# Ring places, query order and the first routing step of a product-key expert kernel

**Profile.** The page is one execution under the profiler, slowest core; times in us unless marked ns, Lnnn a source line. Parts: engine busy times, 40 slices in busy tenths (PEclk is TensorE's granted clock), DMA queues, the critical chain, the costliest instruction groups (busy, mean ns, idle before and its releaser), DMA issues.

```text
span 336.0 us, 5475 instructions; the slowest of 8 cores (333.4 to 336.0 us)
## 1 busy us (share of the span) xinstructions
PE 221.4 (66%) x2198; PEld 136.6 (41%) x2198; DVE 180.0 (54%) x451; ACT 107.6 (32%) x292; POOL 86.8 (26%) x77
## 2 busy tenths in 40 slices
PE   7999989999999999974455923384242332433223
PEld 7999337867768787551012600061000000100001
DVE  2769975635330275539944398344975434443440
ACT  4766436322120141242721313422134122512123
POOL 0000000101000024508474052525335554361000
PEclk9999999998888888876565665567555555555555
DMA  6999999999999719999999999999999999999980
GB/s 181 321 320 343 342 296 334 338 331 339 313 330 336 239 63 288 318 340 340 339 348 330 345 338 347 340 297 345 336 340 348 343 336 343 338 346 333 324 260 19
DMA packets 21170, 104.25 MB, mean 310 GB/s; under 512 B 2488, under 2 KB 3640, under 8 KB 13208
## 3 DMA queue, kind: packets, MB, share of 16 engines
q0 software_dynamic: 9504, 67.11, 58.9%
q1 hardware_dynamic: 11496, 36.77, 33.4%
q10 hardware_dynamic: 144, 0.01, 0.0%
HBM read 103.63 MB, written 0.26 MB: 309 GB/s over the span
## 4 chain that ended last, share of the span: by engine, by line
DMA 45%; PE 38%; DVE 8%; ACT 3%; issue 2%; POOL 1%; SPq 1%; POOLq 1%
DMA rows<-in_w_experts,eidx 31%; DMA rows<-in_w_experts,half_idx 8%; PE ps L1032 6%; DVE rows L966 4%; DMA wb<-in_w_blocks 4%; PE ps L1232 3%; PE ps L1061 3%; PE ps L1269 3%; PE ps L1314 3%; PE ps L1293 3%; PE ps L1255 3%; PE ps L1246 3%; PE ps L1190 2%; DMA chunk_raw<-in_key_chunks 2%; PE ps L1368 2%
## 5 line engine op out<-in xcount | busy, mean ns | idle before, releaser
L1368 PE MATMUL ps<-rows,diag 128*32 128x256 f32 x512 | 63.9, 605 | 101.2 <-ACT diag L617 96.8
L966 DVE SCALAR_TENSOR_TENSOR rows<-rows,hgd 128x1024 f32<-128x1024 f32 x64 | 77.9, 1226 | 75.9 <-DMA rows<-in_w_experts,eidx 72.7
L406 POOL DMA_INDIRECT rows<-in_w_experts,eidx x62 | 77.3, 1247 | 127.9 <-PE ps L1368 80.1
L1368 PEld LDWEIGHTS ps<-rows,diag 128*32 128x32 f32 x512 | 13.9, 139 | 148.3 <-ACT diag L617 141.6
L612 ACT ACTIVATE acts<-dots,stat 128x1 f32<-128x1 f32 x64 | 18.8, 293 | 115.6 <-DVE rows L966 115.5
L617 ACT ACTIVATE diag<-gmask,acts 128x32 f32<-128x32 f32 x64 | 20.6, 322 | 2.1
L1314 PE MATMUL ps<-wb,hg_t 128*32 128x128 f32 x512 | 20.5, 335 | 0.0
L1314 PEld LDWEIGHTS ps<-wb,hg_t 128*32 128x32 f32 x512 | 18.9, 139 | 2.6 <-issue 2.1
L381 POOL TENSOR_TENSOR decay<-decay,r_bc 128x288 f32<-128x288 f32 (+1 forms) x2 | 2.2, 1076 | 61.8 <-DMA decay<-in_decay 50.2
L899 DVE MAX8 topv<-ps 128x8 f32<-128x128 f32 x8 | 2.4, 298 | 18.3 <-PE ps L1325 18.2
L569 ACT ACTIVATE pa<-ps,vecs 128x256 f32<-128x256 f32 x12 | 5.0, 472 | 15.7 <-PE ps L1255 8.6
(11 more groups left out here) (243 smaller groups left out, 409.2 us busy)
## 6 DMA issues: line engine op xcount, KB each, us to landing
wb<-in_w_blocks SPq DMA_DIRECT2D x52, 512.0 KB, 17.6
chunk_raw<-in_key_chunks SPq DMA_DIRECT2D x8, 400.0 KB, 8.4
xr<-in_x_rows SPq DMA_DIRECT2D x4, 512.0 KB, 15.0
xb_raw<-in_x_second SPq DMA_DIRECT2D x2, 512.0 KB, 12.5
rows<-in_w_experts,eidx POOLq DMA_INDIRECT x62, 25.8
rope<-in_rope SPq DMA_DIRECT2D x1, 544.0 KB, 13.1
decay<-in_decay SPq DMA_DIRECT2D x1, 416.0 KB, 13.2
wg<-in_w_gates SPq DMA_DIRECT2D x1, 256.0 KB, 11.4
```

Source lines behind the costliest of these rows:

```text
L406: nc.gpsimd.indirect_dma_start(out=rows[j][:, :, :].rearrange("p a d -> p (a d)"), out_offset=None, in_=w_experts, in_offset=bass.Indirect ...
L966: nc.vector.scalar_tensor_tensor(rows[j][:, 0, :], rows[j][:, 0, :], 1.0, hgd[w][:, :], ALU.mult, ALU.mult, accum_out=dots[:, u, k:k + 1]) ...
L1368: ins = nc.tensor.matmul(ps[tile32(a), w, 0:QUARTER], diag[:, n % DRING, :], rows[place_of(n)][:, 1, a * QUARTER:(a + 1) * QUARTER], start ...
```

**Starting point.**

- time, median of 3: 337.57 us (337.55 to 337.77)
- the profiled execution: 337.81 us
- its span, slowest core: 336.0 us
- busy: PE, DVE, ACT, POOL: 221.4, 180.0, 107.6, 86.8 us
- DMA: 104.25 MB, mean 310 GB/s; the gathers 67.11 MB
- DMA share and rate, 160 to 200 us: 0.99, 340 GB/s
- DMA share and rate, 200 to 240 us: 1.00, 334 GB/s
- DMA share and rate, 240 to 280 us: 0.98, 341 GB/s
- the chain that ended last: DMA 45%, PE 38%, DVE 8% of the span

**Computes.**

```python
h = concatenate([meta, x])                       # 16 + 512 tokens, 1024 wide, float32
h = h + mixer_sublayer(h, ...)                   # mLSTM and retention heads, then w_out
a = rmsnorm(h, norm2_w)
q = (a @ w_query).reshape(TB, 8, 2, 128)         # 8 heads, two sides
s = einsum('thpd,pnd->thpn', q, sub_keys)        # 128 scores on each side
s1, i1 = top_k(s[:, :, 0], 16);  s2, i2 = top_k(s[:, :, 1], 16)
cand = s1[..., :, None] + s2[..., None, :]       # 16 x 16 sums
cidx = i1[..., :, None] * 128 + i2[..., None, :]
top, sel = top_k(cand, 16)
eidx = take_along_axis(cidx, sel)                # 16 of 16384 experts
gate = softmax(top)
act = gelu(einsum('thkd,td->thk', w_down[eidx], a))
h = h + einsum('thk,thkd->td', gate * act, w_up[eidx])
return rmsnorm(h, final_norm_w)[:, 16:]
```

**Patch.** Two ring places are added, in front of the others: one over the weighted tokens of wave 0, one over the decay and gate tables, which wave 0 and wave 1 no longer need; small tiles move to make room. The early token products are cut into halves and single matmul groups, with the first unit's queries between them, and the scores of the second side come ahead of the last half. The first eight pairs of a unit are searched among the 8 x 8 sums of each side's best eight, ahead of the second eight of each side; the 16 x 16 sums are then formed for the second eight pairs alone.

```diff
-ROW_PLACES = ([A_R6 + 8192 * n for n in range(2)] + [A_R4 + 8192 * n for n in (2, 3, 0, 1)]
+A_TOP = A_GB + 1536
+ROW_PLACES = ([A_R7 + 8192, A_DEC] + [A_R6 + 8192 * n for n in range(2)] + [A_R4 + 8192 * n for n in (2, 3, 0, 1)]
               + [A_R3 + 8192 * n for n in range(4)])
-TOKEN_PLACES, VALUE_PLACES = 2, 6
+EARLY_PLACES, TOKEN_PLACES, VALUE_PLACES = 2, 4, 8
...
                 if k % TOP8 == 0:
-                    pool.wait_ge(routed, 2 * u + k // TOP8 + 1)
-                if n < TOKEN_PLACES:
-                    pool.wait_ge(px_done, (5, 9)[n])
+                    pool.wait_ge(routed, 3 * u + (1, 3)[k // TOP8])
+                if n == 0:
+                    pool.wait_ge(v_done, 2)
+                if EARLY_PLACES <= n < TOKEN_PLACES:
+                    pool.wait_ge(px_done, (5, 9)[n - EARLY_PLACES])
...
-            def route_sides(u):
+            def route_best(u):
+
                 for s in range(2):
                     dve.wait_ge(sc_done, 2 * u + s + 1)
                     step(nc.vector.max(topv[:, s, first], scores(s)))
+                    behind()
+                    step(nc.vector.max_index(topi[:, s, first], topv[:, s, first], scores(s)))
+                step(nc.vector.tensor_tensor(top_cand[:, :, :], topv[:, 0, first].unsqueeze(2).broadcast_to([P, TOP8, TOP8]),
+                                             topv[:, 1, first].unsqueeze(1).broadcast_to([P, TOP8, TOP8]), ALU.add))
+                behind()
+                flat = top_cand[:, :, :].rearrange("p a b -> p (a b)")
+                step(nc.vector.max(tv[:, first], flat))
+                nc.vector.tensor_scalar(topf[:, 0, first], topi[:, 0, first], float(NKEY), None, ALU.mult)
+                nc.vector.tensor_copy(topf[:, 1, first], topi[:, 1, first])
+                behind()
+                link(nc.vector.max_index(ti[:, first], tv[:, first], flat))
+                experts(u, 0)
...
-            early_tokens(0)
+            early_tokens(0, 1)
             turn_own(0)
-            early_tokens(1)
-            own_queries(0, range(4))
-            early_tokens(2)
-            own_queries(0, range(4, KD))
-            queries_turned(0)
-            early_tokens(3)
+            early_tokens(0, 0)
+            own_queries(0, range(3))
+            early_tokens(1, 1)
+            own_queries(0, range(3, 5))
+            early_tokens(1, 0)
+            own_queries(0, range(5, 6))
+            early_tokens(2, 1)
+            early_tokens(2, 0)
+            own_queries(0, range(6, KD))
+            join_squares(0)
+            turn_query(0, 0)
+            early_tokens(3, 1, [0])
+            turn_query(0, 1)
+            early_tokens(3, 1, [1])
+            key_scores(0, 0)
+            early_tokens(3, 1, [2])
             key_scores(0, 1)
-            join_squares(0)
+            early_tokens(3, 0)
             for i in range(4):
                 late_tokens(i)
```

More of the change, by code:

```diff
@@ L198, in mixer_peer_kernel @@
         qx = place("qx", A_R7 + 33792, [P, 2, P])
-        hgd = [place(f"hgd{w}", A_R7 + 8192 + 8192 * w, [P, D]) for w in range(WAVES)]
-        gmask = place("gmask", A_R7 + 12288, [P, 2, TOPK, Q])
-        sel_t = place("sel_t", A_XO, [P, 4, P])
-        gain2 = place("gain2", A_RBC, [P, QUARTER])
[L204 to L228, removed]
+        hgd = [place(f"hgd{w}", at, [P, D]) for w, at in enumerate((A_R6 + 16384, A_R7 + 16384))]
+        diag = place("diag", A_R7, [P, DRING, Q])
+        fgain = place("fgain", A_R7 + 1024, [P, QUARTER])
+        sel_t = place("sel_t", A_R7 + 2048, [P, 4, P])
@@ new lines, in mixer_peer_kernel @@
+        gmask = place("gmask", A_R7 + 4096, [P, 2, TOPK, Q])
+        y_out = place("y_out", A_R7 + 24576, [P, WAVES, QUARTER])
+        h_own = place("h_own", A_XO, [P, WAVES, QUARTER])
+        gain2 = place("gain2", A_RBC, [P, QUARTER])
+        junk = place("junk", A_RBC + 1024, [P, QUARTER])
+        sc_rest = place("sc_rest", A_PMR, [P, 2, NKEY])
+        cand = place("cand", A_PMR + 1024, [P, TOPK, TOPK])
+        cand_rest = place("cand_rest", A_PMR + 2048, [P, TOPK * TOPK])
+        eq = [place(f"eq{n}", A_PMR + 3072 + 512 * n, [P, 2 * TOP8, TOP8 * (n + 1)], F16) for n in range(2)]
@@ new lines, in mixer_peer_kernel @@
+        pick = [place(f"pick{n}", A_PMR + 4096 + 512 * n, [P, 2 * TOP8, TOP8 * (n + 1)], F16) for n in range(2)]
+        eidx = place("eidx", A_PMR + 5120, [P, UNITS, TOPK], U32)
+        dist, expd, dots, acts, gates = (place(n, A_PMR + 5376 + 256 * i, [P, UNITS, TOPK])
+                                         for i, n in enumerate(("dist", "expd", "dots", "acts", "gates")))
+        topv = place("topv", A_TOP, [P, 2, TOPK])
+        topi = place("topi", A_TOP + 128, [P, 2, TOPK], U32)
+        topf = place("topf", A_TOP + 256, [P, 2, TOPK], F16)
@@ L229, in mixer_peer_kernel @@
+        top_cand = place("top_cand", A_PMR + 2048, [P, TOP8, TOP8])
+        tv = place("tv", A_TOP + 320, [P, TOPK])
+        ti = place("ti", A_TOP + 384, [P, TOPK], U32)
+        sel = place("sel", A_TOP + 448, [P, 2, TOP8])
+        tj = place("tj", A_TOP + 512, [P, 2, TOP8, 2], U32)
+        half_idx = place("half_idx", A_TOP + 640, [P, 2, 2], U32)
+        gsum = place("gsum", A_TOP + 656, [P, UNITS, 2])
         rows = [place(f"rows{n}", at, [P, 2, D]) for n, at in enumerate(ROW_PLACES)]
@@ L263, in mixer_peer_kernel @@
                              "wo_done"))
-        mv_ready, hrs_ready, hg_ready, h_ready, ht_done, ht_ready, joined, sel_ready, dup_done, dup_ready = (
-            sem(n) for n in ("mv_ready", "hrs_ready", "hg_ready", "h_ready", "ht_done", "ht_ready", "joined", "sel_ready", "dup_done", "dup_ready"))
+        mv_ready, hrs_ready, hg_ready, h_ready, ht_done, joined, sel_ready, dup_done, dup_ready = (
+            sem(n) for n in ("mv_ready", "hrs_ready", "hg_ready", "h_ready", "ht_done", "joined", "sel_ready", "dup_done", "dup_ready"))
         pq_done, pqr_ready, pqt_done, qx_ready, sc_done, sc_used = (
             sem(n) for n in ("pq_done", "pqr_ready", "pqt_done", "qx_ready", "sc_done", "sc_used"))
-        norm_ready, dist_ready, exp_ready, routed, dotted, gated, diag_ready, added, y_squared, y_joined, last_ready, out_ready = (
-            sem(n) for n in ("norm_ready", "dist_ready", "exp_ready", "routed", "dotted", "gated", "diag_ready", "added", "y_squared", "y_joined", "last_ready", "out_ready"))
+        norm_ready, exp_ready, routed, dotted, gated, diag_ready, added, y_squared, y_joined, last_ready, out_ready = (
+            sem(n) for n in ("norm_ready", "exp_ready", "routed", "dotted", "gated", "diag_ready", "added", "y_squared", "y_joined", "last_ready", "out_ready"))
         block = ctx.enter_context(nc.Block())
@@ L365, in _ @@
             sp.wait_ge(late_loaded, 32)
+            sp.wait_ge(px_done, 9)
             sp.dma_start(fgain[:, :], final_gain).then_inc(late_loaded, 16)
@@ L381, in _ @@
                 nc.gpsimd.tensor_tensor(decay[:, cols], decay[:, cols], r_bc[:, 0:WIN[w]], ALU.mult).then_inc(dr_ready, 1)
-            pool.wait_ge(o_done, WAVES)
+            pool.wait_ge(px_done, 4)
             for a in range(4):
@@ L387, in _ @@
             ins.then_inc(sel_ready, 1)
-            pool.wait_ge(px_done, 4)
             nc.gpsimd.memset(pts[0][0:STRIPS, :].bitcast(F32), 0.0).then_inc(sel_ready, 1)
@@ L584, in keep_own @@
             def keep_own(w):
-                act.wait_ge(hg_ready, w + 1)
+                act.wait_ge(hg_ready, 2 * w + 1)
                 nc.scalar.activation(junk[:, :], ps[:, 5, 0:QUARTER], ACT.Square, scale=1.0 / 32, accum_out=squares[:, w:w + 1])
@@ L593, in expert_query @@
                     nc.scalar.copy(pq_rows[:, s, :], ps[:, 2 + s, 0:P]).then_inc(pqr_ready, 1)
+                for s in range(2):
                     act.wait_ge(pqt_done, 2 * u + s + 1)
@@ L602, in exp_gates @@
             def exp_gates(u):
-                act.wait_ge(dist_ready, u + 1)
+                act.wait_ge(routed, 3 * u + 2)
                 w = WAVE_OF[u]
@@ L633, in _ @@
             expert_query(0)
+            own_norm(0)
             gain_tokens(1, 0, pa_act)
             gain_tokens(1, 1, pa_act)
-            own_norm(0)
             gain_tokens(1, 2, pa_act)
@@ L886, in turned_own @@
                 dve.wait_ge(ht_done, w + 1)
-                nc.vector.tensor_copy(hg_t[w][:, :], ps[:, 4, 2 * P:4 * P]).then_inc(ht_ready, 1)
+                nc.vector.tensor_copy(hg_t[w][:, :], ps[:, 4, 2 * P:4 * P]).then_inc(hg_ready, 1)
             iota = consts[:, C_IOTA:C_IOTA + TOPK]
@@ L899, in route_sides @@
                     step(nc.vector.max(topv[:, s, first], scores(s)))
+                    behind()
[10 more added lines that the diff above has]
+                experts(u, 0)
+            def route_sides(u):
+                for s in range(2):
+                    step(nc.vector.match_replace(sc_rest[:, s, :], topv[:, s, first], scores(s), -3.0e38))
                     if s == 1:
@@ L902, in route_sides @@
                     behind()
```

(55 more changed lines are left out.)

**After the run.** The kernel now needs 0.97% less time.

The changed kernel takes 334.39 us (median of 10 runs, 333.59 to 334.95), the kernel before 337.56 us in the same rounds: ratio 0.9903, 95% interval 0.9889 to 0.9916, so 3.2 us faster. The forecast was 331.6 us, 6.0 us faster. The profiled execution took 334.04 us, its slowest core 332.2 us (336.0 before).

A forecast was written before the change was run, and what follows sets the result against it. Bound by the gather transfers, whose earlier start moves the end equally: effective start from 126.3 to 119 us gains 7.3 us by bytes, 6.0 by share; 6.0 was taken, giving 331.6 us, range 330.0 to 333.4.

The forecast's parts named there:

- the earlier issue: Start of the gathers: scores at 114.2 us, routing cut to about 2.8 us, first gather issued at about 117.3, not 121.28.
- what bounds the kernel: Gather phase: 64 gathers of 1 MB per core at about 340 GB/s; an earlier stream start moves the end equally.
- the second term: Behind the first gather: the stream had a hole of 2 us or more between 122 and 140 us, filled by extra places.
- The step that failed: Gather stream's start: full from 119 us on, so the gain is 7.3 us by bytes or 6.0 by share.
- What the places do: Ring at the gathers' start: three places carry 9 us, to 128, past the 125 at which the fourth comes free.
- The way to the other side: Inserted queries delay late tokens and wave 1's output; the ring dries and gives all back, 338.5 us; slower 0.02.

The follow-up runs named there:

- the last two experiments: The whole change unedited, 335.26 us, and the whole change with the first eight pairs routed as before, 337.31 us, both beside the kernel before on one chip.

**Why the direction was right and the size wrong.**

**The main cause of the measured gain is the earlier issue of the first gather.** It went out at 117.8 us instead of 121.1 (means of the cores at the same clock), 3.3 us earlier, and the kernel became 3.2 us faster, from 337.56 to 334.39. The span minus that issue time was 213.4 us before and 213.5 after; holding the first gather back until the second eight pairs were routed, all else kept, made the kernel slower than before (spans 336.6 us, on three cores, for 334.1, and 331.0 for 328.5 at the higher clock). The forecast was about twice as large, 6.0 us. (Spans here and below are means over cores at the same mean granted TensorE clock, near 0.71, the lower, where nothing else is said, or near 0.75, the higher.)

**Right: what bounds the kernel.** The prediction said that the 64 gathers of 1 MB are a stream at about 340 GB/s and that the start of the stream sets the end. It is so: on 16 cores of two kernels, with issues from 111.8 to 121.8 us, the difference between span and first issue stays between 212.6 and 214.7 us. Over the 64 cores of the eight profiled executions it lies between 211.4 (first gather held back) and 216.0 us (ten places with the early issue, where the second gather waited).

**Right but a little too large: the earlier issue.** It forecast scores at 114.2 us (they came at 114.28), 2.8 us of routing (3.3 from the start of the scores' matmul to the indices, as it runs from 114.28 to 117.57; 2.8 from VectorE's first read at 114.75), and issue at 117.3 (117.86). It counted the 2.8 us from the start of the matmul and so lost the half microsecond until VectorE reads; its "about 4.8 us" for the kernel before was 5.3 by its own rows, from 115.70 to 120.99. The 4.0 us expected were 3.4 on the slowest cores, 3.3 in the mean. Of this the routing has the most: with it put back and all else kept the spans were 333.9 us for 331.9, and with TensorE's old order and all else kept 331.5 for 331.3, not taken side by side; without the new routing, order and places together were worth 0.7 us.

**Wrong: the second term, 2 us for a hole behind the first gather.** The step that failed reads "From 119 on the stream is full", from which came a gain of 7.3 us by bytes and 6.0 by share. It took 6.0, to leave room for some of the slow early rate, but nearly all of it remained. The step compared the kernel before as measured, low rates and all, with a stream after that runs at full rate as soon as it starts. The low rates of 122 to 140 us were for the most part no hole that a ring place could fill. They come with the start of the gathers: after the change the engines were busy all of 122 to 126 us and moved 231 GB/s, and 318 GB/s to 140 us. Two lines of arithmetic on like terms show it, on the slowest core of each. From 118 to 140 us the kernel before moved 0.02 + 0.49 + 4.13 = 4.64 MB, the kernel after 0.56 + 0.92 + 4.45 = 5.94 MB; the 1.30 MB between them are 3.8 us at 340 GB/s, and the spans of these two cores differ by 336.0 - 332.2 = 3.8 us. Full rate from 119 us would have moved 7.14 MB, and the 1.20 MB that lack are 3.5 us, the whole of the error (7.3 by bytes for 3.8). Counted from its own first issue the start is the same in both kernels: by the records of the DMA engines, in the 22 us behind the issue the gathers fell short of a full stream at 340 GB/s by 4.8 us in the mean, before (3.9 to 5.2, eight cores) and after (3.8 to 5.6, six cores).

The direct test is the kernel with the two extra places, but the routing and TensorE's order of before (ScalarE's new order stayed): three gathers went out back to back where the second had waited 2.66 us for its place, and the spans were 328.2 us for 328.5 at the higher clock and 333.5 for 334.1 at the lower. In the kernel before, the second gather was issued at 125.1 us and the first was still landing until 127.7 us, so the late second issue opened only a small hole: 0.8 us of idle DMA engines in the mean from 4 to 9 us behind the first issue, 0.02 us after the change. Filling it hardly shortened the start: the engines were then busy with packets that took longer (0.52 us each in the second gather after the change, 0.44 before).

**What the places do.** The prediction had them bridge the time from the first landing to the moment at which the token rows are free. They do, once the issue is early. With the early issue and ten places the second gather waited 3.87 us for the late token products (the sums over the rows that its place held), and spans were 327.1 us for the changed kernel's 326.2 at the higher clock, 333.5 (four cores) for 331.3 at the lower. Alone they brought 0.3 to 0.6 us. Their worth is to keep the gain of the earlier start, not to add one.

**The way to the other side did not come.** The prediction's danger was that the inserted queries delay wave 1, whose end frees four places, and that the ring runs dry. But the late token products began at 115.73 us instead of 116.14, wave 1 was not delayed, and the ring did not run dry before the places of wave 1's values came free: DMA share 1.00 from 140 to 150 us.

**What stays open.** Why the first gathers are slow. They are not slow for want of issued work, since three were queued, nor because of the time in the program, since the low rate moves with the start: with the old routing the first gather went out at 120.3 us, and the rate was 279 GB/s at a share of 0.98 in 122 to 126 us and 285 GB/s to 140 us. Not tested is whether it comes from all eight cores starting their gathers at about the same time. The packets show where the time goes, not why (below).

**What to carry to other kernels.**

When a stream of transfers is the bound, take the gain of an earlier start as the shift of its first issue, and compare the ramp before with the same ramp after; a low rate at a share near 1 is not idle time that more buffers can fill; only a low share can be, and here even the 0.8 us of it gave back little. Ask then what the second and third transfer wait for: extra places were worth 0.3 to 0.6 us alone and about 1 to 2 us once the first issue was early. A top-k whose first half can be found among the best of each side alone lets the first transfers go while the rest is still sorted: that was 2.0 of the 2.7 us on one chip. And before an issue is moved still earlier, look at what fills the queue there: on the two cores at the higher clock the weight blocks already met the first gathers, with a DMA share of 0.97 in 112 to 118 us on one of them, so that there is little idle time left before the stream; this was not tested further.

**What the runs showed of the hardware.**

**The start of the gather stream is slow.** Mean time of an 8 KB packet in the first five gathers, over the cores at 0.71, read from the records of the DMA engines:

```
gather               1      2      3      4      5    later
before (8 cores)   0.38   0.44   0.45   0.43   0.40   0.38 us
after  (6 cores)   0.43   0.52   0.43   0.40   0.39   0.38 us
```

On the six cores of the changed kernel 55 packets that started at 123.0 to 124.2 us, some 4 us after the first packet, took 1.0 to 1.9 us; in the kernel before there were fewer such packets, 16 on eight cores at 126.4 to 127.4 us. By its last packet the second gather landed 4.3 us after the first before and 4.2 us after the change, although its issue was 3.8 us behind the first before and 1.4 us after; the next three followed at 3.6 to 3.8, 3.5 and 3.2 to 3.3 us, and the later ones every 3.1 us. The first packet came 1.8 to 3.1 us behind the start of the issue in both. The Trainium skill, page "DMA: Bandwidth & Descriptors", section "Anatomy of one DMA — SWDGE (gpsimd) path", fits one transfer issued by GpSimd with about 2.0 us and the bytes at 436 GB/s, an estimate of 4.4 us for 1 MB. Here the first gather took 6.0 us from issue to its last packet in the mean of six cores (117.8 to 123.8 us), so the measurement is above that estimate, with eight cores at work.

**TensorE's clock moved the end of a kernel that is bound by transfers.** The granted clock fell from 1.00 to 0.81 between 70 and 80 us on six of eight cores, with TensorE busy throughout in the ten microseconds before (10.00 us on core 0), and stayed at 1.00, the level of 2.4 GHz, on the other two, where it had been just as busy (10.00 us on core 6); 0.81 lies between the two levels of 1.2 and 2.4 GHz. Why these two cores kept the clock is not shown. They issued the first gather at 112.3 us instead of 117.8, and cores at their clock ended 5 us earlier (326.2 us for 331.3 over all runs of the changed kernel). The Trainium skill, page "TensorE: Matmul & The Clock Gate", "Part 1", tells of a peak-current limiter that takes a whole die to 13/16 of the clock once three of its cores run dense matmuls. The 0.81 agrees with that figure; that it is the whole die does not agree with this run, where two cores of a die were at 0.81 and the other two at 1.00.

**The change is worth less where the clock stays high.** At 0.75 it brought 1.9 us on the chip of the last two experiments (328.5 to 326.6, the latter from six cores only), at 0.71 2.7 us (334.6 to 331.9). A run's time is the slowest core's, so that one pair of cores at the lower clock sets it.
